# Sample rows of the state space mixer: samples' states stream past 32 columns of C in column quarters, and ScalarE copies the rows out

## Chip, core and metric

The kernel runs on one core of a Trainium2 chip. The metric is the device time of one execution in microseconds; three runs are summed up by their median. One more execution was profiled, and every row below comes from its trace. TensorE is written PE (PEld its weight loads), VectorE DVE, ScalarE ACT, GpSimd POOL, the engine that issues most loads SP.

## The reference, cut to what matters

The kernel computes one step of a two-layer decoder for 512 prompt tokens and 8 sample tokens that share the weights. Layer 0 mixes by windowed attention and gated linear attention, layer 1 by a state space mixer; each is followed by an MLP. The change lies in the mixer of layer 1. It has 32 heads of 64 channels in 8 groups of 4 heads, and a group shares B and C (128 state rows). A prompt token goes through a chunked scan; a sample token b takes one step:

```
h_b = exp(dt_b A) h_b + dt_b x_b B_b^T        (per head: 64 channels x 128 state rows)
y_b = h_b C_b                                 (64 channels for each head)
```

So for a group and a sample, `y_b` has 256 values, the products of a 128 x 256 state with one column of C. All is fp32.

## The kernel before, in words

Activations lie transposed: 128 partitions of channels by 520 columns, of which 0 to 511 are the prompt and 512 to 519 the samples. A weight block of 128 x 1024 is a "unit" in one of 8 slots of `ring`, loaded by SP when the unit that had the slot is done. A unit is 16 products of 128 x 128 weights with 260 columns (`unit`, line 547), eight for the lower 260 columns in one bank and eight for the upper 260 in the next. Units use two pairs of banks in turn, so a unit may begin only when the unit two before it has been copied out of its pair (`bank_free`, semaphores `copied[0]` and `copied[1]`, shown by the order as `pair0_copied` and `pair1_copied`). An fp32 product appears in the trace as two instructions, called passes here.

The mixer goes through its 8 groups in order. The groups 1 to 6 are three turns of a loop of two groups; groups 0 and 7 stand outside. While group g is mixed, PE also projects group g + 1, in six units `project(0)` to `project(5)` (x in two, B, C, and the gate in two). PE's order in a group (`ssd_mix`) is: transposes, `project(0)`, `ssd_cb`, `project(1)`, `project(2)`, `project(3)` with `sample_y` in it, `ssd_intra` (heads 2 and 3, then heads 0 and 1), `project(4)`, `ssd_inter`, `project(5)`, `ssd_norm`. In group 7 there is no next group, and parts of the output projection stand in their place (`last_project`).

Each engine runs its own list in order, written by hand, and semaphores tie the lists together:

- PE: `sample_y` first waits for `ssm_stepped` (DVE has stepped the states `ss0`); then each of 16 small products takes a 128 x 128 block of `ss0` as weights and one column of C (line 1014), one between every two of the 16 products of `project(3)`. `ssd_intra` for heads 0 and 1 waits for `seg_ready` and for `sample_y_read`.
- ACT (`mix`): copies a projected unit out of its banks with `conv_in` (lines 1367 to 1369; the last of the three signals `copied`), scales and exponentiates the decay tables `seg` (`bounded` and `decays`, lines 1407 and 1414), and applies tanh to the convolutions (`conv_tanh`, line 1375). Between `decays(1)` and `conv_in(nxt, 1)` stands only `bounded(heads[2])`.
- DVE (`mix`): `step_states` (line 2050), `finish(0)`, `taps(1)` (the convolution of the unit that `conv_in(nxt, 1)` copied; lines 1965 and 1968), `finish(1)` and `taps(2)`, then four products of `seg` with `cbm` (line 2073, `seg_ready`), then the samples' sum (line 2075, `sample_y_read`).
- POOL: decays the states, and sends `ss0` out when `ssm_read` says that PE has read it.

Of the kernel before, what the change touches and what calls it, by code (L numbers as in the profile page):

```python
# [17 lines left out]
ACT = mybir.ActivationFunctionType  # L18
AX = mybir.AxisListType.X

P = 128
D = 1024
DC = D // P
TP = 512
NB = 8
T = TP + NB
# [11 lines left out]
GP = BH // 2  # L38
# [10 lines left out]
GW = CI // CG  # L49
# [99 lines left out]
def build(nc, A):  # L149
    ctx = ExitStack()  # L150
    with ctx:
        sems = {}

        def sem(name):
            if name not in sems:
                sems[name] = ctx.enter_context(nc.semaphore(name))
            return sems[name]

        def sb(name, shape, dt=F32, stack=ctx):
            return stack.enter_context(nc.sbuf_tensor(name, shape, dt))  # L160

        def flat(ap):

            names = "abcd"[:len(ap.shape) - 1]
            return ap.rearrange(f"p {' '.join(names)} -> p ({' '.join(names)})")

        B = [ctx.enter_context(nc.psum_tensor(f"bank{i}", [P, 512], F32)) for i in range(8)]
# [15 lines left out]
        dtb = sb("dtb", [P, CH_ALL])  # L183
        nega = sb("nega", [P, CH_ALL])
        parm = sb("parm", [P, CG, PW])
        deltac = sb("deltac", [NB, NB])


        a = ExitStack()
# [27 lines left out]
        foldb = sb("foldb", [NB * AH, NB], stack=a)  # L217
# [41 lines left out]
        m = ExitStack()  # L259
# [21 lines left out]
        conv = sb("conv", [P, 2, 4, T], stack=c)  # L281
# [3 lines left out]
        root = sb("root", [P, 1], stack=c)  # L285
        ystd = sb("ystd", [P, T], stack=c)
        yrstd = sb("yrstd", [P, T], stack=c)
        xdt = sb("xdt", [P, NT, CJ, CHD], stack=c)
        btok = sb("btok", [P, NT, P], stack=c)
        cbm = sb("cbm", [P, NT, P], stack=c)  # L290
# [12 lines left out]
        ss0 = sb("ss0", [P, NB, CJ, CHD], stack=c)  # L303
# [48 lines left out]
        def turns_before(n):  # L352
# [8 lines left out]
        const_tiles = dict(ident=ident, tri=tri, normc=normc, rotm=rotm, cos=cos, sin=sin,  # L361
                           lncount=lncount, selb=selb, rep=rep, ownhead=ownhead, delta=delta, tri64=tri64,
                           mask64=mask64, wglow=wglow, wgate=wgate, bgate=bgate, wonorm=wonorm, wdt=wdt,
                           dtb=dtb, nega=nega, parm=parm, deltac=deltac, foldb=foldb)
        block = ctx.enter_context(nc.Block())

        @block.sync
# [167 lines left out]
        def _(pe):  # L535
# [52 lines left out]
            def gates():  # L588

                n = T_GATE  # L590
                bank_free(n)
                pe.wait_ge(late_consts_in, 16 * len(LATE_CONSTS))
                for cols, half in MATMULS:
                    for k in range(DC):
                        x = mm(half(n)[0:RANK], wglow[:, k], hn[:, k, cols], start=k == 0, stop=k == DC - 1)
                x.then_inc(sem("glow_summed"), 1)

            def rotate(hp):

# [405 lines left out]
            def sample_y(g, d, products):  # L1005


                pe.wait_ge(sem("cbm_ready"), g + 1)
                pe.wait_ge(sem("ssm_stepped"), g * 2 + 2)

                def some(m):
                    for n in range(m * 2 * NB // (products - 1), (m + 1) * 2 * NB // (products - 1)):
                        i, b = n // NB, n % NB
                        x = mm(B[6][:, n:n + 1], flat(ss0[:, b, 2 * i:2 * i + 2, :]),  # L1014
                               conv[:, d, 3, TP + b:TP + b + 1], start=True, stop=True, skip_group_check=True)
                        if n == 2 * NB - 1:
                            x.then_inc(sem("ssm_read"), 1)
                return some

            def ssd_intra(g):  # L1020
# [55 lines left out]
            for t in range(NT + 1):  # L1076
                cols = slice(t * P, (t + 1) * P) if t < NT else slice(TP, T)
                out = B[2 * (n % 2)][0:cols.stop - cols.start, t * CH_ALL:(t + 1) * CH_ALL]
                for k in range(DC):
                    x = mm(out, hn[:, k, cols], wdt[:, k, :], start=k == 0, stop=k == DC - 1)  # L1080
            x.then_inc(sem("dt_summed"), 1)
            for j in range(1, SSD_UNITS):
                ssd_project(0, j)

# [64 lines left out]
        def _(act):  # L1149
# [46 lines left out]
            def copy_next():  # L1196

                w = at[0]
                if w >= U_OUT0:
                    return  # L1200
                at[0] += 1
                if w < U_GLA:
                    n, hp, i = T_ATT + w, w // 3, w % 3
                    if hp:
                        if i < 2:
                            act.wait_ge(sem("rotated"), 2 * hp)
                            act.wait_ge(sem("rope_done"), 2 * hp)
                        else:
                            act.wait_ge(sem("v_turned"), hp)
                            act.wait_ge(sem("v_written"), 16 * hp)  # L1210
                    copy_turn(n, (qraw, kraw, vraw)[i], w + 1, SCALE if i == 0 else 1.0)
                    return
                n, gp, i = T_GLA + w - U_GLA, (w - U_GLA) // 6, (w - U_GLA) % 6
                if w == U_GLA:
                    act.wait_ge(sem("glow_summed"), 1)
                    run(glow[:, 0:LO], lo(T_GATE)[0:RANK], ACT.Copy).then_inc(step, 1)
                    tally.total[id(step)] += 1
                    run(glow[:, LO:T], hi(T_GATE)[0:RANK], ACT.Copy).then_inc(copied[T_GATE % 2], 1)
                if i < 4:
                    copy_turn(n, (qg[:, gp], kg[:, gp], vg[:, 2 * gp], vg[:, 2 * gp + 1])[i], w + 1,  # L1220
                              BK ** -0.5 if i == 0 else 1.0)
                else:

                    act.wait_ge(units_multiplied, w + 1)
                    run(rg[:, 2 * gp + i - 4, 0:LO], lo(n), ACT.Tanh, scale=0.5).then_inc(step, 1)
                    tally.total[id(step)] += 1
                    run(rg[:, 2 * gp + i - 4, LO:T], hi(n), ACT.Tanh, scale=0.5).then_inc(sem("r_tanh"), 1)
# [123 lines left out]
            roots(2)  # L1351
            act.wait_ge(sem("dt_folded"), 1)
            tally.done(run(nega[:], nega[:], ACT.Exp), step)
            run(flat(dtmp[:, 2]), flat(dtmp[:, 1]), ACT.Exp).then_inc(sem("dt_expd"), 1)

            ct = Tally(act)
            cstep, mstep = sem("act_conv_step"), sem("act_ssd_step")
# [29 lines left out]
            def mix(g, d, nxt):  # L1387
# [15 lines left out]
                def bounded(j):  # L1403

                    for t in range(NT):
                        own = F_CUM + CJ * t + j
                        ins = run(seg[:, j, t], seg[:, j, t], ACT.Relu, scale=-1.0, bias=tabg[:, own:own + 1])
                    ins.then_inc(sem("seg_bounded"), 1)
# [3 lines left out]
                def decays(i):  # L1412
                    act.wait_ge(sem("seg_bounded"), g * 4 + (i + 1))
                    run(flat(seg[:, heads[i]]), flat(seg[:, heads[i]]), ACT.Exp, scale=-1.0).then_inc(
                        sem("seg_expd"), 1)
# [6 lines left out]
                if nxt is not None:  # L1422
                    conv_tanh(nxt, 1 - d, 0)
                decays(1)
                bounded(heads[2])
                if nxt is not None:
                    conv_in(nxt, 1)
# [53 lines left out]
        def _(dve):  # L1481
# [438 lines left out]


            norm(2)
            dve.wait_ge(sem("dt_summed"), 1)
            bank = B[2 * (T_DT % 2)]
            do(V.memset(dtmp[:, 0], 0.0))
            do(V.memset(xe[:, :, 0:TAPS - 1], 0.0), "pads_ready")
# [4 lines left out]
            dve.wait_ge(copied[T_DT % 2], turns_before(T_DT) + 1)  # L1931
            f = lambda i: flat(dtmp[:, i])
            do(V.scalar_tensor_tensor(f(1), f(0), -1.0, f(0), ALU.mult, ALU.min), "dt_folded")
            dve.wait_ge(sem("dt_expd"), 1)
            log1p_tail(f(2), f(4), f(5), f(6), f(3))

            do(V.tensor_scalar(f(0), f(0), 0.0, None, ALU.max))
# [85 lines left out]
            def mix(g, d, nxt, prev):  # L2023
# [47 lines left out]
                for i, j in enumerate((2, 3, 0, 1)):  # L2071
                    dve.wait_ge(sem("seg_expd"), g * 4 + (i + 1))
                    mdo(V.tensor_tensor(seg[:, j], seg[:, j], cbm[:], ALU.mult), "seg_ready")
                dve.wait_ge(sem("ssm_read"), g + 1)
                mdo(V.tensor_tensor(yT[:, :, TP:T], yT[:, :, TP:T],
                                    B[6][:, 0:2 * NB].rearrange("p (i b) -> p i b", i=2), ALU.add), "sample_y_read")
                if nxt is not None:
# [96 lines left out]
def _constants():  # L2174
    k = np.arange(P)
    out = {}
    out["ident"] = np.eye(P)
    out["tri"] = k[:, None] <= k[None, :]

    half = AD // 2  # L2180
    rot = np.zeros((P, P))
    for m in range(P):
        rot[m + half if m % AD < half else m - half, m] = -1.0 if m % AD < half else 1.0
    out["rotm"] = rot
    pos = np.concatenate([np.arange(TP), np.full(NB, WIN)]).astype(np.float32)
    freq = np.float32(10000.0) ** (-np.arange(half, dtype=np.float32) / np.float32(half))
    ang = (pos[None, :] * freq[k % half][:, None]).astype(np.float32)
    out["cos"], out["sin"] = np.cos(ang), np.sin(ang)
    dist = k[:, None] - np.arange(TP)[None, :] + (TP - P)
    count = sum(((dist >= 0) & (dist <= w) & (dist % d == 0)).astype(int) for w, d in BRANCHES)  # L2190
    out["lncount"] = np.where(count > 0, np.log(np.maximum(count, 1)), NEVER)
    b = np.arange(NB)
    out["selb"] = np.broadcast_to((b[:, None] == b[None, :])[:, :, None], (NB, NB, P))
    out["rep"] = b[:, None] == np.arange(NB * AH)[None, :] // AH
    out["foldb"] = out["rep"].T
    out["ownhead"] = np.arange(NB * AH)[:, None] % AH == np.arange(AW)[None, :] // AD
    out["delta"] = out["deltac"] = np.eye(NB)
    same = (k[:, None] // CH == k[None, :] // CH) & (k[:, None] <= k[None, :])
    out["tri64"] = same
    out = {n: np.ascontiguousarray(v, dtype=np.float32) for n, v in out.items()}  # L2200
    out["mask64"] = np.ascontiguousarray(same.astype(np.uint32))
    return out
# [116 lines left out]
```

## Time and profile before

| | us |
|---|---|
| median of 3 runs | 1800.07 (1799.7 to 1803.81) |
| profiled execution, its time | 1800.76 |
| profiled execution, span in the trace | 1799.0 |
| PE busy in the span | 1715.2 (95%) |
| DVE, ACT, POOL busy | 1019.3, 393.3, 129.4 |

The span runs from the first to the last instruction; the 1.76 us by which the execution is longer lie around it. Busy PE time counts each instruction to its modelled end, and consecutive ones overlap, so the time that a product takes is read from start to start.

### The profile page before, as it was taken

What the parts mean: (1) busy time and instruction counts of PE and PEld (TensorE: products, weight loads), DVE (VectorE), ACT (ScalarE), POOL (GpSimd) and SP (SyncE); (2) the same over time, 40 slices, a digit from 0 to 9 for tenths busy, and PEclk for the clock granted to TensorE, in tenths of its full rate; (3) what the DMA queues carried; (4) which work ended last, traced back from release to release, by engine and by line L of the source; (5) the groups of instructions that cost most, each with busy time, mean ns of one, the idle gap of its engine ahead of it and who ended that gap; (6) DMA issues with size and microseconds to landing.
All of it is one profiled execution on the core that took longest, in us unless ns stands there. A gap on an engine that the chain in (4) does not pass through costs nothing.

```text
span 1799.0 us, 22733 instructions
## 1 busy us (share of the span) xinstructions
PE 1715.2 (95%) x8378; PEld 1445.0 (80%) x8378; DVE 1019.3 (57%) x1885; ACT 393.3 (22%) x968; POOL 129.4 (7%) x205
## 2 busy tenths in 40 slices
PE   6999999899999999989999999999999999999994
PEld 5776747777888888878888888888888788888883
DVE  4554775565643554545777788787433564445454
ACT  2222012023300221011344324444011320022100
POOL 1000210000000000000111101111000000000001
PEclk9999999899999999998999999999999999999997
DMA  8221531055546654531434333344132332453311
GB/s 276 71 71 58 195 105 61 14 178 196 199 152 257 236 232 181 195 127 55 146 132 156 137 138 105 132 155 175 41 128 95 117 152 82 164 187 118 117 47 48
DMA packets 50257, 244.32 MB, mean 136 GB/s; under 512 B 7624, under 2 KB 10776, under 8 KB 45040
## 3 DMA queue, kind: packets, MB, share of 16 engines
q1 hardware_dynamic: 37392, 123.75, 19.8%
q0 software_dynamic: 12624, 119.21, 17.1%
q8 instruction: 59, 0.97, 0.2%
q14 instruction: 38, 0.31, 0.1%
q10 hardware_dynamic: 144, 0.09, 0.0%
HBM read 227.56 MB, written 82.53 MB: 172 GB/s over the span
## 4 chain that ended last, share of the span: by engine, by line
PE 89%; DVE 7%; issue 1%; DMA 1%; ACT 1%; DVEq 0%; POOL 0%; SPq 0%; ACTq 0%
PE bank L941 43%; PE bank L547 32%; PE bank L1110 3%; PE bank L1014 1%; PE bank L1032 1%; PE bank L1037 1%; PE bank L693 1%; DMA ring<-units 1%; DVE rstd L1492 1%; PE bank L1046 1%; DVE yrstd L2006 1%; PE bank L1080 1%; PE bank L650 1%; DVE ss L2050 0%; PE bank L605 0%
## 5 line engine op out<-in xcount | busy, mean ns | idle before, releaser
L547 PE MATMUL bank<-hn,ring 128*128 128x260 f32 x2304 | 546.8, 391 | 7.0 <-DVE hn L1511 4.9
L547 PEld LDWEIGHTS bank<-hn,ring 128*128 128x128 f32 x2304 | 431.4, 192 | 77.2 <-issue 13.0
L941 PE MATMUL bank<-hid,ring 128*128 128x260 f32 x1024 | 231.0, 382 | 0.0
L941 PEld LDWEIGHTS bank<-hid,ring 128*128 128x128 f32 x1024 | 194.6, 190 | 29.9
L941 PE MATMUL bank<-hid,ssum 128*128 128x260 f32 x768 | 174.2, 382 | 0.0
L941 PEld LDWEIGHTS bank<-hid,ssum 128*128 128x128 f32 x768 | 145.9, 190 | 22.4
L941 PE MATMUL bank<-hn,ring 128*128 128x260 f32 x512 | 125.6, 388 | 1.8 <-DVE hnt L1781 1.8
L941 PE MATMUL bank<-hnt,ring 128*128 128x260 f32 x512 | 123.0, 382 | 0.0
L1801 DVE TENSOR_TENSOR u<-bank,p1c 128x260 f32<-128x260 f32 x48 | 20.6, 429 | 175.5 <-PE bank L941 173.5
L941 PE MATMUL bank<-hnt,ssum 128*128 128x260 f32 x512 | 118.3, 383 | 1.4 <-DVE hid L1810 1.4
L941 PEld LDWEIGHTS bank<-hn,ring 128*128 128x128 f32 x512 | 99.0, 193 | 17.9 <-DVE hnt L1781 2.2
L941 PEld LDWEIGHTS bank<-hnt,ssum 128*128 128x128 f32 x512 | 97.5, 191 | 16.9 <-DVE hid L1810 1.8
L941 PEld LDWEIGHTS bank<-hnt,ring 128*128 128x128 f32 x512 | 97.3, 190 | 14.9
L1317 ACT ACTIVATE hid<-hid 128x260 f32<-128x260 f32 x96 | 40.3, 420 | 253.8 <-DVE hid L1807 175.4
L1806 DVE TENSOR_TENSOR u<-bank,u 128x260 f32<-128x260 f32 x48 | 20.6, 429 | 122.5 <-PE bank L941 122.4
L1968 DVE SCALAR_TENSOR_TENSOR conv<-xe,pg,conv 128x512 f32<-128x512 f32 x96 | 72.2, 752 | 3.4
L1329 ACT ACTIVATE p1c<-bank 128x260 f32<-128x260 f32 x48 | 18.5, 385 | 251.8 <-PE bank L941 251.8
L547 PE MATMUL bank<-mixT,ring 128*128 128x260 f32 x224 | 56.1, 410 | 6.2 <-DVE h L1753 6.2
L941 PE MATMUL bank<-hn,ssum 128*128 128x260 f32 x256 | 61.5, 383 | 0.2
L1767 DVE TENSOR_TENSOR ssum<-ring 128x512 f32<-128x512 f32 x64 | 44.3, 692 | 28.9 <-DMA ring<-units 26.9
L547 PEld LDWEIGHTS bank<-mixT,ring 128*128 128x128 f32 x224 | 44.8, 203 | 17.0 <-DVE h L1753 8.0
L547 PE MATMUL bank<-yout,ring 128*128 128x260 f32 x256 | 56.3, 382 | 0.0
(353 smaller groups left out, 2060.4 us busy)
## 6 DMA issues: line engine op xcount, KB each, us to landing
ring<-units SPq DMA_DIRECT2D x224, 512.0 KB, 4.3
seg<-cums POOLq DMA_DIRECT2D x8, 1024.0 KB, 4.6
ss<-ssm POOLq DMA_DIRECT2D x8, 1024.0 KB, 7.7
xb<-sxs POOLq DMA_DIRECT2D x8, 1024.0 KB, 4.8
out_ssm<-ss POOLq DMA_DIRECT2D x8, 1024.0 KB, 5.9
out_win_k<-cache_k POOLq DMA_DIRECT2D x8, 1022.0 KB, 8.8
out_win_v<-cache_v POOLq DMA_DIRECT2D x8, 1022.0 KB, 6.3
gath<-cache_k POOLq DMA_DIRECT2D x12, 256.0 KB, 6.5
```

What stands on the lines that cost most here:

```text
L547: x = mm(half(n), ring[:, s, k], src[:, first + k, cols], start=start and k == blocks[0], stop=last and k == blocks[-1])
L650: x = mm(B[MIXED][AD * e:AD * e + AD, kt * P:TP], vtok[:, kt, AD * e:AD * e + AD], pt[:, e, PT_AT[kt]:PT_AT[kt] + TP - kt * P], start=kt = ...
L693: x = mm(B[5][rows, :], spt[:, i, b, :], slot[n % SLOTS][:, i], start=False, stop=b % (NB // 2) == NB // 2 - 1 and i == NBR - 1, skip_grou ...
L941: x = mm(bank[:, 0:LO], weight(m, w, q % (DC // 2)), operand(m, q), start=q == 0 and m not in (2, 3), stop=q == every - 1, skip_group_chec ...
L1014: x = mm(B[6][:, n:n + 1], flat(ss0[:, b, 2 * i:2 * i + 2, :]), conv[:, d, 3, TP + b:TP + b + 1], start=True, stop=True, skip_group_check= ...
L1110: x = mm(bank(n), ring[:, w, k], yout[:, part * DC + k, cols], start=part == 0 and k == 0, stop=part == 1 and k == DC - 3, skip_group_chec ...
L1317: ins = run(out, src, ACT.Relu)
L1329: run(p1c[:], B[4][:, 0:LO], ACT.Copy).then_inc(sem("p1_copied"), 1)
L1767: first = tick(V.tensor_tensor(ssum[:, s, 0], a21, a22, ALU.add), "vec_step")
L1801: do(V.tensor_tensor(u2[:], B[5][:, 0:LO], p1c[:], ALU.add), "banks_read")
L1806: do(V.tensor_tensor(u3[:], B[7][:, 0:LO], u2[:], ALU.add), "banks_read")
L1968: cdo(V.scalar_tensor_tensor(out, xe[:, j, tap:tap + TP], pg[:, d, 4 * j + tap:4 * j + tap + 1], out, ALU.mult, ALU.add), "taps_done" if t ...
```

## The change

The samples' product is turned round. Before, states were the weights and a column of C moved. Now `sample_y` issues, ahead of `project(3)`, eight products whose weights are the last 32 columns of C (24 of the prompt, 8 of the samples) and which stream a sample's 256 state columns past them. The four products of a half (4 samples) go to the four column quarters, that is to 32 partitions each of bank 7, and the two halves to its left and right 256 columns. Of each quarter's 32 rows one is wanted. ACT copies the whole bank, 128 x 512, to `yrows` (the first 512 columns of `yrstd`), in its list between `decays(1)` and `bounded(heads[2])`. Behind the 15th product of `project(3)` PE issues four small products with `yrows` as weights and four columns of a 0/1 table `pick`, which select the rows and turn them back to channels by samples in bank 6. DVE adds them as before. `ssm_read` now follows the eight products; `sample_y_ready` follows the four. The table is one more constant load at the start, and some semaphores share a name.

```diff
+        yrows = yrstd[:, 0:2 * GW]
...
             def sample_y(g, d, products):
-                pe.wait_ge(sem("cbm_ready"), g + 1)
+                pe.wait_ge(sem("ssamp_read"), g + 1)
                 pe.wait_ge(sem("ssm_stepped"), g * 2 + 2)
+                last = P // 4
+                for half in range(2):
+                    for i in range(4):
+                        x = mm(B[7][last * i:last * i + last, GW * half:GW * half + GW], conv[:, d, 3, T - last:T],
+                               flat(ss0[:, 4 * half + i]), start=True, stop=True, skip_group_check=True)
+                x.then_inc(sem("ssm_read"), 1)
 
                 def some(m):
-                    for n in range(m * 2 * NB // (products - 1), (m + 1) * 2 * NB // (products - 1)):
-                        i, b = n // NB, n % NB
-                        x = mm(B[6][:, n:n + 1], flat(ss0[:, b, 2 * i:2 * i + 2, :]),
-                               conv[:, d, 3, TP + b:TP + b + 1], start=True, stop=True, skip_group_check=True)
-                        if n == 2 * NB - 1:
-                            x.then_inc(sem("ssm_read"), 1)
+                    if m == products - 2:
+                        pe.wait_ge(sem("cbm_ready"), g + 1)
+                        pe.wait_ge(sem("y_rows_copied"), g + 1)
+                        for i in range(2):
+                            for half in range(2):
+                                x = mm(B[6][:, NB * i + 4 * half:NB * i + 4 * half + 4],
+                                       yrows[:, GW * half + P * i:GW * half + P * i + P],
+                                       pick[:, 4 * half:4 * half + 4], start=True, stop=True, skip_group_check=True)
+                        x.then_inc(sem("sample_y_ready"), 1)
                 return some
...
                 decays(1)
+                act.wait_ge(sem("ssm_read"), g + 1)
+                run(yrows, B[7][:], ACT.Copy).then_inc(sem("y_rows_copied"), 1)
                 bounded(heads[2])
                 if nxt is not None:
                     conv_in(nxt, 1)
...
-                dve.wait_ge(sem("ssm_read"), g + 1)
+                dve.wait_ge(sem("sample_y_ready"), g + 1)
...
+    out["pick"] = k[:, None] == np.arange(NB)[None, :] % 4 * (P // 4) + P // 4 - NB + np.arange(NB)[None, :]
```

How the lists change, in the first group of the loop's body. PE before, from `project(2)` (waits for ring2) to the first small product; `conv,ss` is C and the states, and the rows then alternate to the end of `project(3)`:

```order
L547 MATMUL bank<-hn,ring 128x260 [waits ring2_in,pair0_copied]
L547 MATMUL bank<-hn,ring 128x260 x15
L1009 ISA [waits cbm_ready]
L547 MATMUL bank<-hn,ring 128x260 [waits ring3_in,pair1_copied,ssm_stepped]
L1014 MATMUL bank<-conv,ss 128x1
```

PE of the change, from the same place to the first product of `ssd_intra` (`yrstd` is `yrows`):

```order
L549 MATMUL bank<-hn,ring 128x260 [waits ring2_in,pair0_copied]
L549 MATMUL bank<-hn,ring 128x260 x15
L1011 ISA [waits ssamp_read]
L1015 MATMUL bank<-ss,conv 32x256 [waits ssm_stepped]
L1015 MATMUL bank<-ss,conv 32x256 x7
L549 MATMUL bank<-hn,ring 128x260 [waits ring3_in,pair1_copied]
L549 MATMUL bank<-hn,ring 128x260 x14
L1025 MATMUL bank<-pick,yrstd 128x4 [waits y_rows_copied,cbm_ready]
L1025 MATMUL bank<-pick,yrstd 128x4 x3
L549 MATMUL bank<-hn,ring 128x260
L1037 ISA [waits ssamp_read]
L1043 MATMUL bank<-seg,xdt 64x128 [waits seg_ready]
```

The eight products stand between the last product of `project(2)` and the first of `project(3)`, which still waits for `pair1_copied`. ACT before, at the same place in its list, from `decays(1)` through `conv_in(nxt, 1)`:

```order
L1414 ACTIVATE seg<-seg 128x512 [waits seg_bounded]
L1407 ACTIVATE seg<-seg,tabg 128x128 x4
L1362 REGISTER_ALU
L1367 ACTIVATE xe<-bank 128x260 [waits conv_ready,units_multiplied]
L1368 ACTIVATE xe<-bank 128x252
L1369 ACTIVATE xs<-bank 128x8
```

ACT of the change:

```order
L1425 ACTIVATE seg<-seg 128x512 [waits seg_bounded]
L1437 ACTIVATE yrstd<-bank 128x512 [waits ssm_read]
L1418 ACTIVATE seg<-seg,tabg 128x128 x4
L1373 REGISTER_ALU
L1378 ACTIVATE xe<-bank 128x260 [waits conv_ready,units_multiplied]
L1379 ACTIVATE xe<-bank 128x252
L1380 ACTIVATE xs<-bank 128x8
```

The copy and its wait for `ssm_read` now stand ahead of the three instructions whose last one signals `pair1_copied`. DVE's list is the same, but for the name of the semaphore that its line 2075 waits for.

## Rows read from the trace of the kernel before

**Rows 1.** The page, busy time of each engine.

```profile
PE 1715.2 (95%) x8378; PEld 1445.0 (80%) x8378; DVE 1019.3 (57%) x1885; ACT 393.3 (22%) x968; POOL 129.4 (7%) x205
```

**Rows 2.** Windows, the eight groups: stretch, length, PE busy, granted clock, DMA share, GB/s.

```profile
856.00:1293.00 437.00, 427.92 (x2374) 1.00 0.37 135
```

**Rows 3.** Timeline of PE, group 2: start, duration, engine, line, operands, shape, count.

```profile
970.21 7.18 PE L547 MATMUL bank<-hn,ring 128*128 128x260 f32 x32
977.23 1.05 PE L1001 MATMUL bank<-conv 128*128 128x128 f32 x8
978.12 14.63 PE L547 MATMUL bank<-hn,ring 128*128 128x260 f32 x66
...
992.72 0.69 PE L547 MATMUL bank<-hn,ring 128*128 128x260 f32 x2
...
993.38 0.68 PE L547 MATMUL bank<-hn,ring 128*128 128x260 f32 x2
...
1002.83 1.97 PE L1032 MATMUL bank<-seg,xdt 128*64 128x128 f32 x32
1004.72 1.99 PE L1037 MATMUL bank<-turns,btok 128*128 128x256 f32 x8
```

**Rows 4.** Timeline of ACT, group 2.

```profile
969.48 0.60 ACT L1393 ACTIVATE btok<-bank 128x512 f32<-128x512 f32 x1
970.10 1.28 ACT L1399 ACT_TABLE_LOAD   x1
...
984.26 1.26 ACT L1407 ACTIVATE seg<-seg,tabg 128x128 f32<-128x128 f32 x4
985.43 0.37 ACT L1367 ACTIVATE xe<-bank 128x260 f32<-128x260 f32 x1
...
985.96 0.17 ACT L1369 ACTIVATE xs<-bank 128x8 f32<-128x8 f32 x1
```

**Rows 5.** Timeline of DVE, group 2; in brackets idle time and what ended it.

```profile
985.12 4.13 DVE L2050 SCALAR_TENSOR_TENSOR ss<-xb,conv,ss 128x256 f32<-128x256 f32 x8
...
990.01 0.55 DVE L1965 TENSOR_SCALAR conv<-xe,pg 128x512 f32<-128x512 f32 x1
...
997.69 2.87 DVE L2073 TENSOR_TENSOR seg<-seg,cbm 128x512 f32<-128x512 f32 x4
```

**Rows 6.** Timeline of PE in layer 0: products of 32 weight columns, two column quarters.

```profile
239.84 0.59 PE L693 MATMUL bank<-decays,gprod 128*32 128x512 f32 x1
239.87 0.59 PE L693 MATMUL bank<-gath,gprod 128*32 128x512 f32 x1
240.27 0.59 PE L693 MATMUL bank<-decays,gprod 128*32 128x512 f32 x1
```

**Rows 7.** Line 1032: its engine's idle time ahead of it, us and times.

```profile
  issue: 2.7, 8
```

**Rows 8.** Timelines of PE and DVE, group 3 (first in the loop's body).

```profile
1048.11 0.70 PE L547 MATMUL bank<-hn,ring 128*128 128x260 f32 x2 [0.36 <-DVE ss L2050]
1061.11 1.99 PE L1037 MATMUL bank<-turns,btok 128*128 128x256 f32 x8
1048.82 0.55 DVE L1965 TENSOR_SCALAR conv<-xe,pg 128x512 f32<-128x512 f32 x1
1059.77 0.17 DVE L2075 TENSOR_TENSOR yT<-yT,bank 128x16 f32<-128x16 f32 x1
```

**Rows 9.** A pause of PE in layer 0: timeline, then windows of PE as in Rows 2.

```profile
226.66 0.40 PE L677 MATMUL bank<-ident,sexp 64*128 64x64 f32 x3 [2.99 <-DVE sexp L1669]
...
228.00:229.00 1.00, 0.98 (x3) 0.85 0.00 0
...
231.00:232.00 1.00, 1.00 (x2) 0.50 0.00 0
232.00:233.00 1.00, 1.00 (x4) 0.95 0.00 0
```

**Rows 10.** Window of PE around another pause of layer 0.

```profile
384.00:392.00 8.00, 6.21 (x28) 1.00 0.58 207
```

More of the change, by code:

```diff
@@ L186, in build @@
         deltac = sb("deltac", [NB, NB])
+        pick = sb("pick", [P, NB])
         a = ExitStack()
@@ L363, in build @@
                            mask64=mask64, wglow=wglow, wgate=wgate, bgate=bgate, wonorm=wonorm, wdt=wdt,
-                           dtb=dtb, nega=nega, parm=parm, deltac=deltac, foldb=foldb)
+                           dtb=dtb, nega=nega, parm=parm, deltac=deltac, pick=pick, foldb=foldb)
         block = ctx.enter_context(nc.Block())
@@ L595, in gates @@
                         x = mm(half(n)[0:RANK], wglow[:, k], hn[:, k, cols], start=k == 0, stop=k == DC - 1)
-                x.then_inc(sem("glow_summed"), 1)
+                x.then_inc(sem("narrow_summed"), 1)
             def rotate(hp):
@@ L1080, in _ @@
                     x = mm(out, hn[:, k, cols], wdt[:, k, :], start=k == 0, stop=k == DC - 1)
-            x.then_inc(sem("dt_summed"), 1)
+            x.then_inc(sem("narrow_summed"), 1)
             for j in range(1, SSD_UNITS):
@@ L1214, in copy_next @@
                 if w == U_GLA:
-                    act.wait_ge(sem("glow_summed"), 1)
+                    act.wait_ge(sem("narrow_summed"), 1)
                     run(glow[:, 0:LO], lo(T_GATE)[0:RANK], ACT.Copy).then_inc(step, 1)
@@ L1353, in _ @@
             tally.done(run(nega[:], nega[:], ACT.Exp), step)
-            run(flat(dtmp[:, 2]), flat(dtmp[:, 1]), ACT.Exp).then_inc(sem("dt_expd"), 1)
+            run(flat(dtmp[:, 2]), flat(dtmp[:, 1]), ACT.Exp).then_inc(sem("gate_expd"), 1)
             ct = Tally(act)
@@ L1922, in _ @@
             norm(2)
-            dve.wait_ge(sem("dt_summed"), 1)
+            dve.wait_ge(sem("narrow_summed"), 2)
             bank = B[2 * (T_DT % 2)]
@@ L1933, in _ @@
             do(V.scalar_tensor_tensor(f(1), f(0), -1.0, f(0), ALU.mult, ALU.min), "dt_folded")
-            dve.wait_ge(sem("dt_expd"), 1)
+            dve.wait_ge(sem("gate_expd"), GP + 1)
             log1p_tail(f(2), f(4), f(5), f(6), f(3))
```

## The prediction

> **What bounds the kernel now.** I read the page first: of five engines only PE is near full, 95% of the span [rows 1]. An average over stages says little, so I cut out the mixer with windows: of its 437 us PE is busy 427.92, at the full granted clock [rows 2]. So in a group time is set by PE, and a change there counts in two ways: by what PE's own list gets shorter or longer, and by waits that PE does not have today. For the second I read the timelines of PE, ACT and DVE of one group side by side [rows 3 to 5]. Group 2 serves as the pattern; the timelines of groups 0, 1, 4 and 6 agree with it, and in 3 and 5, where DVE comes late out of the loop's jump, PE waits a little for DVE [rows 8], which is worked out apart.
>
> **Units of the sum.** A pass of 260 columns takes (977.23 - 970.21) / 32 = 0.219 us, a product of two passes 0.438 [rows 3]. `project(1)` begins at 978.12, so `project(2)` ends 64 passes later; I call that moment E = 992.14. With the small products between them the products come every 993.38 - 992.72 = 0.66 us, so each small product costs 0.66 - 0.438 = 0.22, 3.6 us for 16 [rows 3]. They stand in no one's shadow: PE has no pause there.
>
> **What is removed.** 16 small products for each group, -3.6 us of PE.
>
> **What is added on PE.** First, eight products of 256 columns past 32 columns of C. The trace has no such burst, only its relatives. A pass of 256 columns with full width starts 0.22 to 0.23 us after the one before it: line 1037 does 8 in 1.99 with 0.39 for the last, 0.229, and the 260-column passes stand at 0.219; I take 0.22. (An instruction of this length lasts 7.18 - 31 x 0.219 = 0.39, longer than its distance to the next.) How far do quarters run side by side? In layer 0 products of 32 weight columns alternate between two quarters: pairs start 0.03 us apart, and the next pair 0.43 later, which is one pass of 512 columns [rows 6]. A pair is the second pass of one product and the first of the next: PE starts passes in order, and the second pass of a product must wait for the first in its own quarter. So a stream of such products costs one pass for each, however many quarters there are. Line 1032 agrees, with column halves: 16 products of 128 columns in 1004.72 - 1002.83 = 1.89 us, 0.118 each [rows 3], near one pass of 128 columns at the pace of the longer ones (0.219 x 128 / 260 = 0.108) and far from two. A change of the column width also costs a pause ahead of the first weights, 2.7 us in 8 times, 0.34 for each [rows 7]. So the burst's last pass starts at E + 0.34 + 8 x 0.22 = E + 2.10 and, with the 0.39 that it lasts, is done at E + 2.49. Bounds: all quarters truly at once, last pass at E + 1.0 (two rounds of two passes); no overlap at all, 16 passes, E + 3.64.
>
> The page "TensorE: Matmul & The Clock Gate" of the Trainium skill, Part 3 (packing small matmuls), says that products in distinct column groups run concurrently, 2.38 times faster with three. By that the lower bound would be nearer, and the sum about 1820. Rows 6 show two quarters at once but at one pass for each product, so I stay with the rows; no row shows four.
>
> Second, four small products with `yrows` as weights. They are as large in weights as the removed ones, so I price each like those, 0.22, together 0.9. If the wait ahead of them were long it would matter, but ACT's copy is done long before the 15th product (next part).
>
> PE's list alone: -3.6 + 0.34 + 1.76 + 0.9 = -0.6 us for each group. That is all that happens in group 7, which has no `conv_in`.
>
> **What is moved: the wait in ACT's list.** In groups 0 to 6 this outweighs everything else. ACT is through with `decays(1)` at 984.26 [rows 4], and today goes straight on with `bounded(heads[2])` and `conv_in(nxt, 1)`, whose last copy ends at 985.96 + 0.17 = 986.13. Now the copy of the rows stands between, and it waits for `ssm_read`, which PE can't give before E + 2.49, since the burst stands behind `project(2)` in PE's list. So ACT stands still from 984.3 to 994.6, and behind it:
>
> - the copy, 128 x 512 out of a bank, 0.62 from start to start by line 1393: to E + 3.11;
> - `bounded(heads[2])`, 985.43 - 984.26 = 1.17: to E + 4.28;
> - the three copies of `conv_in(nxt, 1)`, 0.70: `pair1_copied` comes at about E + 5.05 with 0.07 for the signals.
>
> Two engines wait for that signal. PE: `project(3)` can't begin before E + 5.05, where before it began at E; its burst ends at E + 2.3, so PE stands idle some 2.7 us. DVE: `taps(1)` began at 990.01, now at E + 5.05 = 997.2, 7.2 us later. Behind `taps(1)` on DVE stand `finish(1)`, `taps(2)` and the four products with `seg`, and PE's `ssd_intra` waits for these.
>
> What of it can be hidden? From `taps(1)` to the end of the four products it is 997.69 + 2.87 - 990.01 = 10.55 us [rows 5]; its own waits for ACT's tanh and copy lie inside and stay, as ACT has time for them. Then the samples' sum, 0.17, with signals 0.25. So `ssd_intra` may begin with heads 0 and 1 at E + 5.05 + 10.55 + 0.25 = E + 15.85. Before, line 1032 began at 1002.83, and half of its 1.89 later, at E + 11.64, came heads 0 and 1. **Each of groups 0 to 6 gets longer by 15.85 - 11.64 = 4.2 us.** PE itself would be ready earlier: `project(3)` with the four small products ends at E + 5.05 + 7.01 + 0.9 = E + 12.96, so DVE's list is what comes last, by about 2 us beyond the 0.95 of heads 2 and 3. The same from DVE's side: it is late by 7.2 us and had 11.64 - (997.69 + 2.87 + 0.25 - 992.14) = 3.0 to spare. The saving of 0.6 on PE is thus lost in these groups.
>
> Group 3 the same way: `project(3)` starts when the states are stepped, 1048.11. Heads 0 and 1 came 0.95 ahead of line 1037, at 1060.16, 12.05 later; from `taps(1)` to the samples' sum it is 1059.77 + 0.17 - 1048.82 = 11.1 [rows 8], so now 5.05 + 11.1 + 0.05 = 16.2. The difference is 4.2 again.
>
> Behind `ssd_intra` nothing gives it back: the next work of PE depends on it in order, and DVE, which is late too, has the same work left. `project(4)`, `ssd_inter`, `project(5)` and the norm keep their distances.
>
> The load of `pick` is 4 KB at the start, read first in the mixer, from 856 us [rows 2]; the whole program until then hides it. The earlier `ssm_read` lets POOL send the states sooner; what follows it on POOL waits for `states_kept`, so nothing comes of it.
>
> **Sum.** 7 x 4.2 - 0.6 = +28.8 us on 1800.76, the profiled execution's own time (span 1799.0 and 1.76 around it), 1829.6; it lies 0.7 above the median of the runs, so against that: **1829 us, slower by 1.6%.** With the bounds of the burst: 4.2 - 1.1 = 3.1 for each of seven and -1.7 in the last, +20, 1820; and 4.2 + 1.54 = 5.7 and +1, +41, 1841.
>
> **Rivals.**
>
> *The clock falls in the new pauses.* After an idle 2.99 us ahead of 226.66 the granted clock fell, in the window from 228, to 0.50, that is 1.2 instead of 2.4 GHz, and was back in the window from 232: some 3.4 us at half pace by the three windows' means [rows 9]. Around an idle 1.8 us within 384 to 392 it stayed at 1.00 [rows 10]. The new pause, 2.7, is nearer to the first. The same page of the Trainium skill, in "Why this matters for your kernels", warns that an idle gap between bursts sends the clock down; rows 9 agree. A fall of 3.4 us in `project(3)` costs 1.7, and PE has about 2 us to spare there, since DVE comes last: nothing in the sum. A fall twice as long, or a second one after the pauses at `ssd_intra` that lasts into `project(4)`, where PE is the bound, costs 3.4 - 2.0 = 1.4 or 1.7 for each of seven groups, 10 to 12 us: about 1840.
>
> *DVE's delay is absorbed.* If the list from `taps(1)` on closed up, for example because ACT's tanh came without wait, PE's own pause would be left: heads 0 and 1 at E + 12.96 + 0.95 = E + 13.9, so 13.9 - 11.64 = 2.3 more for each of seven, less 0.6: +15, about 1815. Against it: nothing in the change shortens that list, and it can't begin earlier.
>
> *Faster.* If the burst came before ACT reaches the copy, nothing would wait, and each group would save 0.6: 8 x 0.6, 1795. For that `ssm_read` must come by E - 2.5 (so that copy, `bounded` and `conv_in` end at E), 5 us ahead of what I work out. The states are stepped at 989.25, E - 2.9 [rows 5], so data would allow a part of it; PE's list, in which the burst stands behind `project(2)`, does not.
>
> *No change.* DVE's delay would have to be within the 3.0 us that it has to spare in group 2, and it has none in group 3, where PE waits for it [rows 8]; the copy, `bounded` and `conv_in` alone take 2.5 behind E + 2.49.
>
> **How the numbers follow.** The forecast, with its burst between the bounds, 0.66 (own range 1820 to 1841); clock 0.22; absorbed 0.06; faster 0.04; no change 0.02. A measurement of this kernel can tell some 0.3%, 5.4 us, from no change: slower has 0.66 + 0.22 + 0.06 = 0.94, same 0.02, faster 0.04. The range leaves out part of the clock's case, the absorbed and the last two: 1817 to 1843.
>
> **What would show it.** In the changed profile: ACT idle about 10 us ahead of its copy, ended by PE's eight products; PE idle about 2.7 us ahead of `project(3)`, ended by ACT's copies to `xs`; DVE idle 7 us ahead of `taps(1)`; about 3 us of idle in `ssd_intra`, ended by `seg` and the samples' sum; each of groups 0 to 6 about 4.2 us longer. Wrong would be: no wait of PE ahead of `project(3)`, a burst far from 2.1 us, a granted clock under 0.95 in the groups, or idle time that grows behind `ssd_intra`.

## The result, and the profile after

The changed kernel took 1824.78 us in the median (1822.79 to 1829.54, 4 runs) against 1801.94 before (1799.7 to 1808.83, 4 runs): ratio 1.0127, 95% interval 1.0099 to 1.0155. Forecast were 1829 and slower, range 1817 to 1843.

The profiled execution of the change took 1829.54, the most of its runs, and part of that is not the change's: PE begins the mixer at 864.23 where before it began at 856.06. In the nine profiles of this study that moment lies anywhere between 852.56 and 864.55, though all nine kernels have the same lists up to there but for one small constant. So profiles are compared below by the mixer alone, from PE's first transpose of group 0 to the first product of the output projection that waits for DVE (856.06 to 1311.09 before, 864.23 to 1339.95 after). It took 455.03 before and 475.72 after, **+20.7**. The page of the changed kernel, busy time of each engine, against [rows 1]:

```profile
PE 1722.3 (94%) x8314; PEld 1439.5 (79%) x8314; DVE 1019.6 (56%) x1885; ACT 397.1 (22%) x976; POOL 128.9 (7%) x205
```

The window of its mixer, against [rows 2]:

```profile
864.00:1340.00 476.00, 443.50 (x2385) 0.97 0.34 124
```

PE has 32.5 us of idle time in its window. The window of rows 2 ends 18 us short of the mixer's end; over the whole mixer of the kernel before, PE has 10.7:

```profile
856.00:1311.00 455.00, 444.35 (x2448) 1.00 0.35 130
```

The mean granted clock is 0.97 where it was 1.00. Who waits for whom in the changed mixer (total us, times, longest):

```profile
ACT yrstd L1437 <- PE bank L1015: 72.4, 8, 14.6
DVE conv L1978 <- ACT xs L1380: 43.6, 15, 6.4
PE bank L549 <- ACT xs L1380: 17.4, 7, 2.5
```

That is the chain of the prediction: ACT's copy waits for the burst in 8 groups, and behind it DVE's `taps(1)` and PE's `project(3)` wait for `conv_in` in 7 (the 15 waits of DVE's row are those of several units; `taps(1)` has 7 of them, 35.3 us). Group 2 again, timeline of PE, against [rows 3]:

```profile
993.68 14.19 PE L549 MATMUL bank<-hn,ring 128*128 128x260 f32 x64
1007.80 1.07 PE L1015 MATMUL bank<-ss,conv 128*32 128x256 f32 x16
1011.36 8.53 PE L549 MATMUL bank<-hn,ring 128*128 128x260 f32 x30 [2.48 <-ACT xs L1380]
1019.72 0.95 PE L1025 MATMUL bank<-pick,yrstd 128*128 128x4 f32 x8
1020.53 0.68 PE L549 MATMUL bank<-hn,ring 128*128 128x260 f32 x2
1021.15 2.25 PE L1043 MATMUL bank<-seg,xdt 128*64 128x128 f32 x32
1023.33 2.00 PE L1048 MATMUL bank<-turns,btok 128*128 128x256 f32 x8
```

E, the end of `project(2)`, is 993.68 + 64 x 0.219 = 1007.70 here. ACT, against [rows 4]:

```profile
1008.94 0.60 ACT L1437 ACTIVATE yrstd<-bank 128x512 f32<-128x512 f32 x1 [9.03 <-PE bank L1015]
1009.43 1.26 ACT L1418 ACTIVATE seg<-seg,tabg 128x128 f32<-128x128 f32 x4
1010.60 0.37 ACT L1378 ACTIVATE xe<-bank 128x260 f32<-128x260 f32 x1
...
1011.13 0.18 ACT L1380 ACTIVATE xs<-bank 128x8 f32<-128x8 f32 x1
```

DVE, against [rows 5]:

```profile
1011.41 0.55 DVE L1978 TENSOR_SCALAR conv<-xe,pg 128x512 f32<-128x512 f32 x1 [5.89 <-ACT xs L1380]
...
1019.09 2.87 DVE L2086 TENSOR_TENSOR seg<-seg,cbm 128x512 f32<-128x512 f32 x4
1021.99 0.17 DVE L2088 TENSOR_TENSOR yT<-yT,bank 128x16 f32<-128x16 f32 x1
```

From `taps(1)` to the end of the products with `seg` it is 1021.96 - 1011.41 = 10.55 us, as forecast. Heads 0 and 1 come 0.95 ahead of line 1048, at 1022.38, E + 14.68: 3.04 later than before, and group 2 grew by as much, to 0.01. The eight groups in us; group 0 begins with the first transpose, each other group with its transposes of x, which wait for ACT (line 993 before, 995 after). The kernels are those of the next section:

| group | 0 | 1 | 2 | 3 | 4 | 5 | 6 | 7 | mixer |
|---|---|---|---|---|---|---|---|---|---|
| before | 57.77 | 55.45 | 55.44 | 56.39 | 55.44 | 56.75 | 55.44 | 62.35 | 455.03 |
| changed | 61.76 | 58.85 | 58.49 | 59.34 | 58.49 | 59.43 | 58.49 | 60.87 | 475.72 |
| e1 | 56.28 | 53.96 | 53.96 | 56.43 | 53.96 | 56.50 | 53.95 | 60.88 | 445.92 |
| e2 | 71.79 | 57.70 | 57.69 | 57.70 | 64.37 | 69.28 | 57.69 | 62.36 | 498.58 |
| e3 | 61.77 | 60.49 | 58.50 | 60.95 | 58.49 | 61.06 | 58.50 | 63.06 | 482.82 |
| e4 | 60.94 | 58.90 | 58.54 | 59.46 | 58.54 | 59.50 | 58.53 | 60.90 | 475.31 |
| e6 | 57.49 | 55.61 | 55.23 | 56.51 | 55.23 | 56.56 | 55.24 | 60.87 | 452.74 |
| e7 | 59.36 | 57.33 | 56.98 | 60.06 | 56.97 | 57.33 | 56.97 | 59.01 | 464.01 |
| e8 | 56.52 | 54.30 | 52.64 | 57.89 | 52.15 | 59.28 | 52.18 | 59.01 | 443.97 |

### The profile page after: what moved, and what is told of

The parts are those of the page before. It is cut to its first block, busy times and chain, and to the rows that moved or that the text cites. A ratio compares the mean times of both kernels' runs of the same rounds, so it can differ in the third digit from the quotient of the medians.

```text
span 1827.7 us, 22622 instructions
## 1 busy us (share of the span) xinstructions
PE 1722.3 (94%) x8314; PEld 1439.5 (79%) x8314; DVE 1019.6 (56%) x1885; ACT 397.1 (22%) x976; POOL 128.9 (7%) x205
## 4 chain that ended last, share of the span: by engine, by line
PE 85%; DVE 9%; ACT 2%; issue 2%; DMA 1%; DVEq 0%; POOL 0%; ACTq 0%; SPq 0%
PE bank L943 42%; PE bank L549 30%; PE bank L1121 2%; DVE conv L1981 2%; PE bank L1048 1%; PE bank L695 1%; PE bank L1043 1%; DMA ring<-units 1%; DVE seg L2086 1%; DVE rstd L1505 1%; PE bank L1057 1%; DVE yrstd L2019 1%; PE bank L1091 1%; PE bank L652 1%; ACT seg L1418 0%
## 5 line engine op out<-in xcount | busy, mean ns | idle before, releaser
L549 PEld LDWEIGHTS bank<-hn,ring 128*128 128x128 f32 x2304 | 449.4, 197 | 106.5 <-ACT xs L1380 20.8
L943 PEld LDWEIGHTS bank<-hn,ring 128*128 128x128 f32 x512 | 98.8, 193 | 17.7 <-DVE hnt L1794 2.2
```

The costliest lines, as they stand in the source:

```text
L549: x = mm(half(n), ring[:, s, k], src[:, first + k, cols], start=start and k == blocks[0], stop=last and k == blocks[-1])
L943: x = mm(bank[:, 0:LO], weight(m, w, q % (DC // 2)), operand(m, q), start=q == 0 and m not in (2, 3), stop=q == every - 1, skip_group_chec ...
```

## The experiments

**e1, the copy moved to where ACT is idle.** In `mix` of ACT:

```diff
                 decays(1)
-                act.wait_ge(sem("ssm_read"), g + 1)
-                run(yrows, B[7][:], ACT.Copy).then_inc(sem("y_rows_copied"), 1)
                 bounded(heads[2])
...
                     conv_in(nxt, 2)
+                act.wait_ge(sem("ssm_read"), g + 1)
+                run(yrows, B[7][:], ACT.Copy).then_inc(sem("y_rows_copied"), 1)
+                if nxt is not None:
                     conv_tanh(nxt, 1 - d, 2)
```

Expected:

> The changed kernel, with ScalarE's copy of the rows and its wait moved behind conv_in(nxt, 2), where ScalarE was idle in the kernel before. Theory (the place of the copy's wait in ScalarE's list is what costs): the signal pair1_copied comes as early as before, the pause ahead of project(3) is gone, and what is left is TensorE's own balance, about -1.7 us for groups 0, 1, 2, 4 and 6, -1.5 for the last and about 0 in groups 3 and 5, where VectorE comes last: some 10 us faster than the kernel before, about 1791. Rival (the turned product itself costs: burst, copy, four small products): still slower than before, 1805 to 1820.

Measured: 1791.74 (1786.81 to 1798.57, 8 runs), ratio 0.9959, interval 0.9943 to 0.9975. Timeline of PE, group 2:

```profile
985.93 1.07 PE L1015 MATMUL bank<-ss,conv 128*32 128x256 f32 x16
986.93 6.84 PE L549 MATMUL bank<-hn,ring 128*128 128x260 f32 x30
993.61 0.95 PE L1025 MATMUL bank<-pick,yrstd 128*128 128x4 f32 x8
994.42 0.69 PE L549 MATMUL bank<-hn,ring 128*128 128x260 f32 x2
995.03 1.97 PE L1043 MATMUL bank<-seg,xdt 128*64 128x128 f32 x32
```

And ACT's copy in the same group:

```profile
988.28 0.61 ACT L1447 ACTIVATE yrstd<-bank 128x512 f32<-128x512 f32 x1
```

`project(3)` follows the burst with no pause, the copy waits for nothing in groups 0 to 6, and a group is 1.5 shorter than before, except 3 and 5, where PE waits for DVE. The same burst, copy and small products are in it: the loss was the copy's place. Of the versions that compute everything, it alone beats both kernels.

**e6, the copy one step down**, between `conv_in(nxt, 1)` and `bounded(heads[3])`; the same two lines are moved.

Expected:

> The changed kernel, with ScalarE's copy and its wait one step further down: behind conv_in(nxt, 1) and ahead of bounded(heads[3]), so that only what comes after conv_in(nxt, 1) stands behind the wait. Theory (what counts is which work stands behind the wait, and whether someone waits for that work): project(3) starts without a pause and taps(1) on time; conv_tanh(1) comes 2.6 us late in groups 0, 1, 2, 4 and 6, which is nearly the 3.0 us that VectorE has to spare there, and not late in groups 3 and 5, where ScalarE is ahead anyway: 0 to -0.5 for each group, -1.5 in the last, 1797 to 1800, between the kernel before and the version with the copy behind conv_in(nxt, 2) (1791.7). Rival (the wait in ScalarE's list costs at any place before ScalarE's idle time): near the changed kernel, 1815 to 1825.

Measured: 1799.45 (1795.75 to 1805.55, 12 runs), ratio 0.9992, interval 0.9977 to 1.0006; the groups differ from before by -0.3 to +0.2, the last by -1.5. ACT's copy in group 2, and PE's `ssd_intra` there:

```profile
998.20 0.60 ACT L1440 ACTIVATE yrstd<-bank 128x512 f32<-128x512 f32 x1 [7.26 <-PE bank L1015]
1006.57 1.09 PE L1043 MATMUL bank<-seg,xdt 128*64 128x128 f32 x16 [0.33 <-DVE seg L2086]
1008.32 1.09 PE L1043 MATMUL bank<-seg,xdt 128*64 128x128 f32 x16 [0.66 <-DVE yT L2088]
```

So the same copy, with the wait ahead of it, has three prices by its place: against the kernel before the mixer is 20.7 us longer, 2.3 shorter and 9.1 shorter. ACT stands still 7.26 us here, and `project(3)` does not wait for it. But the place is not free: groups 0, 1, 2, 4 and 6 are 1.2 to 1.7 longer than in e1, most of it where PE now waits 1.0 to 1.4 us for DVE in `ssd_intra`. Late work costs nothing only as far as the engine behind it has time to spare.

**e2, the wait alone in the kernel before:**

```diff
                 decays(1)
+                if nxt is not None:
+                    act.wait_ge(units_multiplied, nxt * SSD_UNITS + (U_SSD + 2 + 1))
                 bounded(heads[2])
```

Expected:

> The kernel before, where ScalarE waits at the same place (between decays(1) and bounded(heads[2]), groups 0 to 6) for the end of project(2), and nothing else is changed: no burst, no copy, no small products. Theory (the wait costs): project(3) starts about 2.2 us late in five groups and 1.3 in groups 3 and 5, +13 us, about 1815, and up to 12 us more, 1827, if the clock falls in the pause, since here TensorE comes last and has nothing to spare. Rival (burst, copy or small products cost): no change, 1798 to 1804.

Measured: 1841.44 (1833.92 to 1842.69, 4 runs), ratio 1.0214, interval 1.0189 to 1.024. That is 14 us above the 1827 that the theory allowed at most. Groups 1, 2 and 6 grew by 2.25 and group 3 by 1.31, as worked out. Groups 0, 4 and 5 grew by 14.0, 8.9 and 12.5: there the clock fell, and for longer than expected. Windows of PE in group 0, around its `project(3)`:

```profile
880.00:882.00 2.00, 1.92 (x6) 0.58 0.43 174
882.00:884.00 2.00, 2.00 (x8) 0.50 0.00 0
...
902.00:904.00 2.00, 2.00 (x22) 0.50 1.00 291
904.00:906.00 2.00, 2.00 (x14) 0.94 0.90 311
```

So the wait itself costs as forecast, and the clock can add far more where PE comes last. The rival is out: none of burst, copy and four small products is in this kernel.

**e3, the pause filled** with products that nobody reads:

```diff
                 x.then_inc(sem("ssm_read"), 1)
+                pe.wait_ge(sem("cbm_ready"), g + 1)
+                for i in range(5):
+                    mm(B[6][:, 252:512], ident[:], conv[:, d, 3, 0:260], start=True, stop=True,
+                       skip_group_check=True)
```

Expected:

> The changed kernel, with five products of 260 columns (2.2 us of TensorE, into a free part of bank 6, read by no one) behind the burst, where TensorE stands idle 2.5 us. The granted clock should then stay at 1.00 in project(3), where in the changed kernel it falls to 0.50 for some 3.3 us. Theory (VectorE comes last, the slow clock lies in time that TensorE has to spare): within 3 us of the changed kernel, 1822 to 1826. Rival (the fall of the clock is a good part of the loss): 8 to 12 us faster than the changed kernel, about 1814.

Measured: 1830.63 (1828.57 to 1835.64, 5 runs), ratio 1.0171, interval 1.0152 to 1.0191: neither, but slower. Timeline of PE, first heads 0 and 1 of group 1 with the wait ahead of them, then `project(3)` of group 2, at full pace (6.84 where the changed kernel took 8.53):

```profile
955.55 1.81 PE L1047 MATMUL bank<-seg,xdt 128*64 128x128 f32 x16 [0.83 <-DVE yT L2092]
...
1004.72 6.84 PE L549 MATMUL bank<-hn,ring 128*128 128x260 f32 x30
```

Windows of PE behind the first of these rows:

```profile
956.00:957.00 1.00, 1.00 (x13) 0.50 0.00 0
...
959.00:960.00 1.00, 1.00 (x5) 0.91 0.00 0
```

In groups 2, 4 and 6 the clock stayed up and the group took 58.5, exactly what the changed kernel took: PE just waits longer for DVE. In groups 1, 3 and 5 the clock fell in `ssd_intra` instead, and on into `project(4)`, and each is 1.6 longer than in the changed kernel; the last group, without a pause to fill, is 2.2 longer by the five products. 3 x 1.63 + 2.19 = 7.1, the whole difference of the mixers. Group 0 took the same in both, 61.8, with a fall in `ssd_intra` in both. So the same fall is free in `project(3)` and costs 1.6 when it lies in `ssd_intra` and `project(4)`.

**e4, the burst in another order**, half inside quarter:

```diff
-                for half in range(2):
-                    for i in range(4):
+                for i in range(4):
+                    for half in range(2):
```

Expected:

> The changed kernel, with the eight products in another order: both halves of a quarter one after the other, then the next quarter. It asks why the burst took 1.07 us where 2.5 was forecast. If passes start in order and one that must wait for its own quarter holds up those behind it: each quarter's four passes one after the other, the last pass starts 2.6 us behind the first, the burst takes 3.0 us, and seven groups get 1.9 longer each: about 1838. If each quarter takes its own passes as it comes free, whatever the order: the burst stays at 1.1 us and the time at 1824.

Measured: 1821.95 (1820.71 to 1823.55, 4 runs), ratio 1.0115, interval 1.0095 to 1.0134. The burst of group 2:

```profile
1001.36 1.09 PE L1015 MATMUL bank<-ss,conv 128*32 128x256 f32 x16
```

1.09 against 1.07: the order within the burst does not matter here, and a pass that waits for its quarter did not hold up those of others.

**e8, without 15 of the 16 small products; e7, the same with the wait of e2.**

```diff
                         i, b = n // NB, n % NB
+                        if n < 2 * NB - 1:
+                            continue
```

Expected of e8:

> The kernel before without 15 of its 16 small products of a group (so the samples' part of y is not computed), nothing else. It prices what the change removes. By rows, 15 x 0.22 = 3.3 us of TensorE's list for each group, of which VectorE's list lets 3.0 through in groups 0, 1, 2, 4 and 6 and nothing in groups 3 and 5: 5 x 3.0 + 3.3 = 18 us faster, 1783. If the small products cost the whole 3.3 in every group: 26 us, 1775. If they are hidden: 1801.

Expected of e7:

> The kernel before without 15 of its 16 small products of a group (so the samples' part of y is not computed), and with ScalarE's wait for the end of project(2) ahead of bounded(heads[2]) in groups 0 to 6. Theory: project(3) starts 2.1 us late, but what comes last is VectorE's list, taps(1) to the samples' sum: heads 0 and 1 at E + 13.0 instead of E + 11.64, +1.4 in five groups, +1.0 in groups 3 and 5, -3.3 in the last: 1807, that is 24 us above the same kernel without the wait; and a fall of the clock lies in time that TensorE has to spare, so no jump to 1841 as with the small products in place. Rival (the wait itself, by PE's pause, sets the loss): PE's list is 3.3 us shorter, so the pause of 2.1 is more than paid for: below the kernel before, 1790 to 1797.

Measured: e8 1791.7 (1785.77 to 1798.42, 6 runs), ratio 0.9938, interval 0.9915 to 0.9961; e7 1811.6 (1809.43 to 1818.43, 6 runs), ratio 1.0062, interval 1.0039 to 1.0085. Groups 2, 4, 6 and 7 of e8 gave the 2.8 to 3.3 us that were expected. Groups 3 and 5 got longer, by 1.5 and 2.5, and 0 and 1 gave only 1.2. Timeline of PE, group 3:

```profile
1061.44 1.09 PE L1034 MATMUL bank<-seg,xdt 128*64 128x128 f32 x16 [2.54 <-DVE seg L2075]
```

The window behind it:

```profile
1064.00:1066.00 2.00, 2.00 (x16) 0.50 0.10 39
```

In groups 3 and 5 PE came earlier, waited 2.5 us for DVE, and the clock fell ahead of `project(4)`: my 18 us had left that out. In groups 0 and 1 the clock did not fall there. PE waited 1.8 and 1.9 us for DVE in `ssd_intra`, since DVE's products with `seg` ended 1.2 and 1.5 later from the group's start than before; why they did stays open. e7 lies 20 us above e8 in the mixer and in the medians, for an expected 24. Against before, groups 0, 1, 2, 4 and 6 grew by 1.5 to 1.9 (expected 1.4), group 3 by 3.7, with a fall of the clock from its `ssd_intra` on, and group 5 by 0.6 (expected 1.0). The rival, a kernel faster than before, did not come, and there was no jump as in e2, so the theory's mechanism holds, but not its sizes.

## Why the prediction was right, point by point

**The wait and its followers.** Shown. ACT stood still for 9.03 us ahead of the copy (forecast "about 10"), PE 2.48 (2.7) and DVE 5.89 (7) ahead of what waited. e1 and e6 show that the place is what mattered, e2 that the wait alone is enough. Where 4.2 was forecast for each, groups 0 to 6 grew by 2.7 to 4.0.

**DVE comes last.** Shown: heads 0 and 1 followed the samples' sum in group 2, the filled pause of e3 gave nothing, and group 3 grew by 2.95, group 2 by 3.05, though the one had a wait before and the other had 3.0 to spare. Of the "about 3 us of idle in `ssd_intra`" only 1.7 came where the clock was full (group 4: 1.03 and 0.66), and less where a slow `project(3)` had used it up; the forecast's own times, E + 13.9 and E + 15.85, leave 1.9.

**The burst.** This is the term that was mis-sized. Forecast: done at E + 2.49, one pass for each product. Measured: 16 passes within 1.07 us, the last starting 0.69 behind the first, three passes of 0.23; with 0.10 instead of 0.34 ahead of it the copy began at E + 1.24. That is the lower bound, all four quarters at once, for which the sum was 1820 (+20 us; the mixer grew by 20.7). The prediction had named a burst far from 2.1 us as a sign of being wrong, and this one came. The failed step is the reading of rows 6 and of line 1032 as a rule "one pass for each product, however many quarters". Line 1032 has two halves side by side; with two, a queue in strict order and free halves give the same pace, so its pace could not tell them apart. Rows 6 could have, read with PE's list. The products there do not alternate between two quarters: `sample_mix` (line 693) has those of four samples for one quarter, then those of four samples for the other, six passes a sample. The rows around those of rows 6:

```profile
235.98 4.03 PE L693 MATMUL bank<-decays,gprod 128*32 128x512 f32 x9
239.42 0.62 PE L693 MATMUL bank<-gath,gprod 128*32 128x512 f32 x1
...
240.70 0.59 PE L693 MATMUL bank<-decays,gprod 128*32 128x512 f32 x1
```

`decays` holds the third and the fourth sample here (12 passes, 0.43 us apart), and `gath` the fifth, whose first pass begins at 239.42. Three passes of the fourth sample (239.84, 240.27 and 240.70) stand ahead of it in the list and begin after it. So passes that waited for their own quarter did not hold up one for another quarter. A pair is two products in two quarters, and within its quarter each product costs two passes. e4 shows the same for four quarters. The page "TensorE: Matmul & The Clock Gate" of the Trainium skill, Part 3, says that products in distinct column groups run concurrently, and here the trace agrees: four quarters ran together, 16 passes in the time of four.

The pause ahead of the burst was mis-sized by a misread row. The 2.7 us of rows 7 are idle time of the weight loads (PEld), not of PE, and the burst has the same 0.34 there (kernel before, then the change):

```profile
1002.82 1.73 PEld L1032 LDWEIGHTS bank<-seg,xdt 128*64 128x64 f32 x32 [0.34 <-issue]
1007.80 0.59 PEld L1015 LDWEIGHTS bank<-ss,conv 128*32 128x32 f32 x16 [0.34 <-issue]
```

PE itself started line 1032 0.31 us behind the pass ahead of it, as it did with the burst: 0.10 more than the 0.219 of a pass. The copy was mis-sized too: 0.49 from start to start where I took 0.62 from a line that a table load follows. 4.2 - 1.25 - 0.13 leaves 2.8; the other 0.2 of the 3.04 lies for the most part between the samples' sum and heads 0 and 1.

**PE's own list.** Group 7 gained 1.48 where I had -0.6, with the burst's lower bound -1.7; the four small products took 0.81 by PE's starts (1020.53 - 1019.72) for 0.9.

**The rival with the clock.** The fall came, but not the price. In the changed kernel the window of group 4 (1103 to 1161) has the full clock, that of group 6 has a fall:

```profile
1103.00:1161.00 58.00, 52.88 (x293) 1.00 0.35 127
1221.00:1279.00 58.00, 54.42 (x293) 0.97 0.35 127
```

Both groups took 58.49 us. The fall in `project(3)` lies in PE's spare time, as forecast. Group 0, with +3.99 the dearest, is the exception: there the fall came later, in `ssd_intra`. Its `ssd_intra` in the changed kernel and a window of PE over its end, then both in e4, which has the same work and no fall there:

```profile
902.43 3.63 PE L1043 MATMUL bank<-seg,xdt 128*64 128x128 f32 x32 [1.19 <-DVE seg L2086]
905.00:906.00 1.00, 1.00 (x11) 0.52 0.00 0
896.82 1.09 PE L1043 MATMUL bank<-seg,xdt 128*64 128x128 f32 x16 [1.20 <-DVE seg L2086]
898.48 1.09 PE L1043 MATMUL bank<-seg,xdt 128*64 128x128 f32 x16 [0.57 <-DVE yT L2088]
896.00:900.00 4.00, 2.61 (x34) 1.00 0.41 131
```

From the start of the burst to line 1048 it is 906.00 - 889.51 = 16.49 us in the changed kernel and 899.51 - 883.85 = 15.66 in e4, and group 0 took 61.76 and 60.94. So 0.8 of the 3.99 is the clock's, and the 3.2 that is left lies among the 2.7 to 3.4 of the others. The rival's mechanism, a fall that reaches work where PE is the bound, thus came in one of seven groups.

**What stays open.** The medians differ by 22.8 us, the mixers of two profiles by 20.7; with executions that differ by up to 12 us ahead of the mixer, I can't say whether the other 2 us are the change's. That the profiled execution, 1829.54, falls on the 1829.6 of the sum is luck: 8.2 of the 28.8 us by which it is longer lie ahead of the mixer. Why group 1 grew by 3.4 and group 5 by only 2.7 is open too.

## What to carry to other kernels

A copy is not priced by its duration: ask what its engine would have done next, and who waits for that. Here a copy of 0.6 us, with its wait ahead of `conv_in(nxt, 1)`, made each of seven groups some 3 us longer; behind `conv_in(nxt, 2)` it waited for nothing in them, and the kernel became faster than before. When rows are to decide between two mechanisms, check first that they would differ in those rows, and read them beside the engine's list: in rows 6 only the list tells which pass overtook which.

## What the runs showed that I had not expected

The half clock can last much longer than the 3.4 us of [rows 9]. In e2, where products of 260 columns alternate with one-column products, it stayed at 0.50 for 24 us in group 0 (from 880 to 904), all through `project(3)`, and rose only in `ssd_intra` behind it; in the changed kernel, whose `project(3)` is one dense run, a fall in the same place lasted 3.4 us (group 2, windows of PE):

```profile
1011.00:1012.00 1.00, 0.64 (x2) 0.89 0.99 418
1012.00:1013.00 1.00, 1.00 (x4) 0.50 1.01 426
...
1015.00:1016.00 1.00, 1.00 (x6) 0.90 0.00 0
```

e7 has the same wait as e2 and one of the 16 one-column products. Its clock fell behind the pause in groups 0 and 4 too, each time for 3.4 us and not for 24 and 14 (windows of PE, group 0 and group 4):

```profile
884.00:888.00 4.00, 4.00 (x12) 0.57 0.15 59
1116.00:1120.00 4.00, 4.00 (x12) 0.57 0.02 6
```

So the one-column products, which cost 0.22 us each at full clock, also make the kernel before touchier: a pause of 2.0 to 2.2 us ahead of them cost up to 14 us. In four of e2's seven groups a pause of 2.0 us brought no fall; what decides it no run here shows. And pauses do not just add their own length: filling a pause in e3 and taking work off PE in e8 made some groups longer, since PE then waited for DVE at another place, and the clock fell where nothing hides it.
